# First block, start of attention: gated tiles made before the first head is rotated, first scores issued inside the last projection

## The chip, the cores and the metric

One core of a Trainium2 chip runs the whole program in one launch. The metric is the device time of one execution in microseconds (us); the kernel before takes 1816.42 us, the median of 3 runs (1815.16 to 1818.26). The engines are PE (matrix products), DVE (vector), ACT (activations), POOL (GpSimd) and SP, which only issues DMAs. Each works through its own instruction list in the order written; they meet at semaphores.

## The reference

A sequence of 512 tokens of width 1024 goes through two blocks. The first block has two layers; only its mixer is touched here:

```
n = rmsnorm(h);  u, v_sgu, q, k, v_att = split(n @ w_in)
y_sgu = gelu(u) * (causal(w_s) @ rmsnorm(gelu(v_sgu)) + b_s)      # 4 groups of 128 channels
q, k  = partial rope(q, k)                                         # 4 heads, two maps of 64 each
p     = softmax(mask(q k^T / 8))                                   # per head, map and block of 128 queries
y_att = rmsnorm((p[map 0] - lam * p[map 1]) @ v) * (1 - lambda_init)
h     = h + concat(y_sgu, y_att) @ w_out;   then a convolved feed-forward part
```

The second block (recurrence, compressed and window attention, feed-forward) comes after and is not changed.

## The kernel before, in words

All activations stay on chip, features on the partitions. Every large product is made of three PE products, high part by high part, high by low, low by high (lines 2499 to 2501, `product`), so each weight quarter needs a high part (ACT, line 1089) and a low part (POOL, line 1003, two SBUF inputs), and each activation tile a high part (ACT, `split_hi`, line 1137) and a low part (DVE, `split_lo`, line 1707).

In a layer l the stage of interest runs like this. PE projects the q and k of head 0 (`project(0, 0)`, `project(0, 1)`), forms the four spatial mixing products of the gate (`mix`, line 2695, into four PSUM banks), projects q and k of head 1 (`project(1, 0)`, `project(1, 1)`, 24 products each) and then enters a loop of 21 steps. In step n it issues the two score products of (head n//4, query block n%4), line 2752; from n = 3 the value product of three steps before, line 2761; half of a projection of a later head (12 products); and the transposes of the probabilities of step n - 2, line 2703.

DVE makes, for each group g, the gated tile: `sgu_gate(g)` is a scalar_tensor_tensor from the PSUM bank (line 1914) and a tensor_tensor with u (line 1920); ACT then takes its high part (`sgu_hi(g)`) and DVE its low part (`sgu_lo(g)`). The tiles `tb` are three in a ring, so gate 3 waits for `sgu_lo(0)`. Head 0 is rotated by DVE (`rope(0, j)`, lines 1904, 1905, 1907), from rows that SP has swapped by DMA (line 871) after ACT copied the projection out of PSUM (`qk_out`, line 1213). Heads 1 to 3 are rotated by POOL (lines 1037 to 1040). The first scores wait for both tiles of head 0 (`qk_ready`).

In step n DVE takes the masked maxima of step n's scores (line 1960, negated on line 1966), then turns step n - 1's exponentials into probabilities: reciprocal of the sums (line 1974), the second one multiplied by minus lambda (line 1975), and lines 1979 and 1980 on the tile. ACT makes the exponentials of step n after the maxima (line 1244) and copies the transposed probabilities of step n - 2 to SBUF (line 1254), in this order; line 2761 of the next step reads that copy. In the steps 6, 10, ... DVE also copies a finished head out of PSUM (line 1986).

The order of the gates before: DVE runs gate 0, rope(0, 0), gate 1, rope(0, 1), low part 0 ahead of the loop; gate 2 and low part 1 in step 0, gate 3 and low part 2 in step 1, low part 3 in step 3. ACT takes high parts 0 and 1 ahead of the loop, 2 in step 0 and 3 in step 2. PE issues all of `project(1, 1)` before the scores of step 0.

Of the kernel before, what the change touches and what calls it, by code (L numbers as in the profile page):

```python
# [22 lines left out]
ALU = mybir.AluOpType  # L23
# [3 lines left out]
P = 128  # L27
S = 512
# [452 lines left out]
def build(nc, a):  # L481
    STR = plan()
    BK = bank_plan(STR)
# [5 lines left out]
    with ExitStack() as ctx:  # L489
# [64 lines left out]
        full = [sem(f"full{i}") for i in range(8)]  # L554
# [92 lines left out]
        def emptied(e, key):  # L647

            b, n = BK[key][:2]
            e.wait_ge(free[b], n + 1)  # L650
# [419 lines left out]
        def _(act):  # L1070
# [97 lines left out]
            for l in range(DEPTH):  # L1168
# [42 lines left out]
                def qk_out(t, j):  # L1211

                    act.activation((qT, kT)[j][:, t, :], filled(act, ("qk"[j], l, t))[:, :], ACT.Copy,
                                   scale=0.125 if j == 0 else 1.0).then_inc(freed(("qk"[j], l, t)), 1)
# [7 lines left out]
                def sgu_hi(g):  # L1222
                    k = SPL["sgu", l] + g
                    split_hi(k, tb[:, k % 3, :], x_hi[:, g, :])

                sgu_hi(0)
                ensure(gqk + 3 + LOOK)
                sgu_hi(1)
                qk_out(1, 0)
                ensure(gqk + 4 + LOOK)  # L1230
                for n in range(ATT_STEPS):
                    if (copied := copy_at(n)) is not None:
                        qk_out(*copied)
                    if (tile := tile_at(n)) is not None:
                        ensure(gqk + 2 * tile[0] + tile[1] + 1 + LOOK)
                    if n in OUT_STEPS:
                        ensure(STR["outs", l].g0 + OUT_STEPS[n][0] // 2 + 1 + LOOK)
                    if n < 16:
                        i = n % 4
                        act.wait_ge(max_ready, l * 16 + n + 1)  # L1240
                        for m in range(2):
                            sc = scores[n % 2][:, m, 0:(i + 1) * P]
                            c = 2 * (n % 2) + m
                            act.activation(sc, sc, ACT.Exp, bias=nmx[:, c:c + 1], accum_out=lsum[:, c:c + 1])\
                                .then_inc(exp_ready, 1)
                    if n == 0:
                        sgu_hi(2)
                    if 0 <= n - 2 < 16:
                        v = n - 2
                        i, uv = v % 4, l * 16 + v  # L1250
                        t_ = filled(act, ("T", l, v))
                        if uv >= 2:
                            act.wait_ge(pv_done, uv - 1)
                        act.activation(pT[v % 2][:, 0:(i + 1) * P], t_[:, 0:(i + 1) * P], ACT.Copy)\
                            .then_inc(freed(("T", l, v)), 1)
                    if n >= 6 and (n - 6) % 4 == 0:
                        hd = (n - 6) // 4
                        if hd < HEADS:
                            square(("sub", l), hd, headT[:, hd, :], (freed(("O", l, hd)), BK["O", l, hd][1] + 1))
                    if n == 2:  # L1260
                        sgu_hi(3)
                    if n == 16:
                        emptied(act, ("subsum", l, HEADS - 2))
                        if NRM["sub", l][0] >= 1:
                            act.wait_ge(rstd_ready, NRM["sub", l][0])
                        act.activation(rt[:, 0:NT * (HEADS - 1)], subsum[:, 0:NT * (HEADS - 1)], ACT.Sqrt, bias=eps,
                                       scale=1.0 / P).then_inc(sub_root, 1)
                    if n == 17:
                        for hd in range(HEADS - 1):
                            k = SPL["sub", l] + hd  # L1270
                            split_hi(k, tb[:, k % 3, :], n_hi[:, HT + hd, :])
# [400 lines left out]
        def _(dve):  # L1672
# [185 lines left out]
            for l in range(DEPTH):  # L1858
# [83 lines left out]

                dve.wait_ge(sgub_in, 16)
                sgu_gate(0)
                rope(0, 0)
                sgu_gate(1)
                rope(0, 1)
                sgu_lo(0)
                for n in range(ATT_STEPS):
                    if n - 1 in OUT_AT:  # L1950
                        add_out("outs", OUT_AT.index(n - 1))
# [17 lines left out]
                    if 0 <= v < 16:  # L1969
                        w = (v % 4 + 1) * P  # L1970
                        c = 2 * (v % 2)
                        uv = l * 16 + v
                        dve.wait_ge(exp_ready, 2 * uv + 2)
                        link(dve.reciprocal(rec[:, c:c + 2], lsum[:, c:c + 2]))
                        dve.tensor_tensor(rec[:, c + 1:c + 2], rec[:, c + 1:c + 2], lamneg[:, l:l + 1], ALU.mult)
                        sc = scores[v % 2]
                        if v >= 2:
                            filled(dve, ("T", l, v - 2))
                        link(dve.tensor_scalar(probs[v % 2][:, 0:w], sc[:, 0, 0:w], rec[:, c:c + 1], None, ALU.mult))
                        dve.scalar_tensor_tensor(probs[v % 2][:, 0:w], sc[:, 1, 0:w], rec[:, c + 1:c + 2],  # L1980
                                                 probs[v % 2][:, 0:w], ALU.mult, ALU.add).then_inc(probs_ready, 1)
# [6 lines left out]
                    if n >= 7 and (n - 7) % 4 == 0 and (n - 7) // 4 < HEADS - 1:  # L1988
# [2 lines left out]
                        dve.tensor_copy(subsum[:, hd * NT:hd * NT + NT], ps[4][:, 0:NT])\  # L1991
                            .then_inc(freed(("subsum", l, hd)), 1)
                        emptied(dve, ("subsum", l, hd))
                    if n < 2:
                        sgu_gate(2 + n)
                    if n in (0, 1, 3):
                        sgu_lo(min(1 + n, 3))
                    if n == 17:
                        dve.wait_ge(sub_root, l + 1)
                        dve.reciprocal(rstd[:, 0:(HEADS - 1) * NT], rt[:, 0:(HEADS - 1) * NT]).then_inc(sub_rstd, 1)  # L2000
# [482 lines left out]
        def _(pe):  # L2483
# [175 lines left out]
            for l in range(DEPTH):  # L2659
# [74 lines left out]
                pe.wait_ge(vn_ready, l + 1)  # L2734
                for g in range(HT):
                    mix(g)
                project(1, 0)
                project(1, 1)
                for t in range(NT):
                    emptied(pe, ("va", l, t))  # L2740
                for n in range(ATT_STEPS):
                    if n < 16:
                        hd, i = n // 4, n % 4
                        if i == 0:
                            if hd == 0:
                                pe.wait_ge(qk_ready, 2 * l + 2)
                            else:
                                pe.wait_ge(rope_set, 6 * l + 2 * hd)
                        for m in range(2):
                            out = bank(("S", l, n, m))  # L2750
                            r = slice(64 * m, 64 * m + 64)
                            pe.matmul(out[:, 0:(i + 1) * P], qT[r, hd, i * P:(i + 1) * P], kT[r, hd, 0:(i + 1) * P],
                                      start=True, stop=True).then_inc(full[BK["S", l, n, m][0]], 1)
                    v = n - 3
                    if 0 <= v < 16:
                        hd, i = v // 4, v % 4
                        if i == 0:
                            bank(("O", l, hd))
                        emptied(pe, ("T", l, v))
                        for kt in range(i + 1):  # L2760
                            last = pe.matmul(ps[5][:, i * P:(i + 1) * P], va[:, kt, hd * P:(hd + 1) * P],
                                             pT[v % 2][:, kt * P:(kt + 1) * P], start=(kt == 0), stop=(kt == i))
                        last.then_inc(pv_done, 1)
                    if n == OUT_AT[-1]:
                        out_tile("outs", DT - 1, x_hi, x_lo)
                    if n == OUT_AT[0]:
                        pe.wait_ge(lo_ready, SPL["sgu", l] + HT)
                    if n in (7, 11, 15):
                        head_sums((n - 7) // 4)
                    if (tile := tile_at(n)) is not None:  # L2770
                        project(tile[0], tile[1], (tile[2],))
                    if n == 15:
                        out_tile("outs", 5, x_hi, x_lo, range(0, 2))
                    if n in (15, 16, 17):
                        turn(n - 2)
                    if n == 15:
                        out_tile("outs", 5, x_hi, x_lo, range(2, HT))
                    elif n in OUT_STEPS and n != OUT_AT[-1]:
                        m, k0, k1 = OUT_STEPS[n]
                        out_tile("outs", m, x_hi, x_lo, range(k0, k1))  # L2780
                    if n == 17:
                        pe.wait_ge(sub_rstd, l + 1)
                        for hd in range(HEADS - 1):
                            spread_head(hd)
                    if 0 <= n - 2 < 13:
                        turn(n - 2)
# [454 lines left out]
```

## Time and profile before

| | us |
|---|---|
| runs timed: median (lowest to highest) of 3 | 1816.42 (1815.16 to 1818.26) |
| profiled execution: its own time | 1814.2 |
| its span, first to last instruction | 1812.5 |
| mean granted TensorE clock, share of full speed | 0.994 |

The profile is of one execution. Times in it count from the start of the span. A row of a timeline gives the start, the duration, engine and source line, what is written from what, and in brackets how long the engine was idle before and what ended it. The two layers of the first block pass the stage around 90 to 200 us and 660 to 770 us.

### The profile page before, as it was taken

Reading aid. Unit: us, or ns where it says so; the run is one execution under the profiler, and the core shown is the slowest. Engines: PE = TensorE matmul, PEld = TensorE weight load, DVE = VectorE, ACT = ScalarE, POOL = GpSimd, SP = SyncE. Lnnn points to the kernel's source line nnn. Section 1 sums busy time; section 2 is a strip of 40 time slices with the busy share of each in tenths; the row PEclk is TensorE's granted clock in tenths of the full one; section 3 lists DMA queues with packets and bytes.
Section 4 is the critical chain, followed back from the end, with each engine's and each line's share of the span. In section 5 each row is a group of like instructions: output and inputs, shape, how many; then the busy total and the mean of one; then the engine's idle time right before and its main releaser. Section 6 shows DMA issues by size and latency. Waiting matters only on the chain. (4 is left out here: it accounts for less than half of the span.)

```text
span 1812.5 us, 26067 instructions
## 1 busy us (share of the span) xinstructions
PE 1765.2 (97%) x8977; PEld 1440.3 (79%) x8977; DVE 1122.1 (62%) x1826; ACT 780.8 (43%) x1270; POOL 1037.3 (57%) x1265
## 2 busy tenths in 40 slices
PE   8999999999999999999999999999999999999998
PEld 6876888888888886788888888877666778988886
DVE  4788656566656338766666655644476567655665
ACT  5434543333334335453333333466566663333332
POOL 6574445555465557364555554457311558888885
PEclk9999999999999999999999999999999999999999
DMA  7221224443423221133444332413201112233221
GB/s 253 94 102 50 82 82 151 150 151 115 150 93 117 93 98 54 48 105 112 144 162 148 130 115 82 140 49 118 92 1 48 47 47 94 94 117 114 96 93 47
DMA packets 103206, 184.70 MB, mean 102 GB/s; under 512 B 7322, under 2 KB 67404, under 8 KB 101068
## 3 DMA queue, kind: packets, MB, share of 16 engines
q1 hardware_dynamic: 102940, 183.44, 28.8%
q8 instruction: 54, 0.88, 0.2%
q14 instruction: 36, 0.29, 0.1%
q10 hardware_dynamic: 176, 0.07, 0.0%
HBM read 180.35 MB, written 2.10 MB: 101 GB/s over the span
## 5 line engine op out<-in xcount | busy, mean ns | idle before, releaser
L1003 POOL TENSOR_TENSOR w_lo<-raw,w_hi 128x256 fp32r<-128x256 f32 (+1 forms) x1124 | 911.6, 845 | 751.0 <-ACT w_hi L1089 747.5
L2499 PE MATMUL ps<-n_hi,w_hi 128*128 128x512 f32 (+1 forms) x1320 | 507.1, 384 | 3.9 <-ACT zc L1394 1.8
L2501 PE MATMUL ps<-n_hi,w_lo 128*128 128x512 f32 (+1 forms) x1320 | 501.1, 380 | 0.0
L2500 PE MATMUL ps<-n_lo,w_hi 128*128 128x512 f32 (+1 forms) x1320 | 500.7, 379 | 0.0
L1089 ACT ACTIVATE w_hi<-raw 128x1024 fp32r<-128x1024 f32 (+2 forms) x331 | 307.8, 937 | 359.6 <-PE ps L2501 240.8
L2499 PEld LDWEIGHTS ps<-n_hi,w_hi 128*128 128x128 f32 x1320 | 249.0, 189 | 53.1 <-issue 6.0
L2501 PEld LDWEIGHTS ps<-n_hi,w_lo 128*128 128x128 f32 x1320 | 249.0, 189 | 48.0
L2500 PEld LDWEIGHTS ps<-n_lo,w_hi 128*128 128x128 f32 x1320 | 249.3, 189 | 45.4 <-issue 0.2
L2043 DVE TENSOR_TENSOR ps<-ps,sq 128x512 f32<-128x512 f32 x88 | 61.3, 699 | 179.8 <-PE ps L2501 177.4
L2499 PE MATMUL ps<-x_hi,w_hi 128*128 128x512 f32 x416 | 167.0, 401 | 0.1
L2501 PE MATMUL ps<-x_hi,w_lo 128*128 128x512 f32 x416 | 162.6, 391 | 0.0
L2500 PE MATMUL ps<-x_lo,w_hi 128*128 128x512 f32 x416 | 162.4, 390 | 0.0
L1303 ACT ACTIVATE zc<-ps,cpar 128x512 f32<-128x512 f32 x88 | 68.3, 776 | 197.7 <-DVE ps L2043 197.7
L2064 DVE TENSOR_TENSOR h<-h,ps 128x512 f32<-128x512 f32 x176 | 111.3, 678 | 64.7 <-PE ps L2501 64.7
L2499 PEld LDWEIGHTS ps<-x_hi,w_hi 128*128 128x128 f32 x416 | 78.3, 188 | 22.6 <-DVE h L2064 6.4
L2499 PE MATMUL ps<-w_hi,n_hi 128*128 128x512 f32 x224 | 91.0, 406 | 3.7 <-DVE n_lo L1751 1.5
L2501 PEld LDWEIGHTS ps<-x_hi,w_lo 128*128 128x128 f32 x416 | 78.2, 188 | 16.7
L2500 PEld LDWEIGHTS ps<-x_lo,w_hi 128*128 128x128 f32 x416 | 78.3, 188 | 14.7
L2501 PE MATMUL ps<-w_hi,n_lo 128*128 128x512 f32 x224 | 87.4, 390 | 0.0
L2500 PE MATMUL ps<-w_lo,n_hi 128*128 128x512 f32 x224 | 87.4, 390 | 0.0
L2499 PE MATMUL ps<-w_hi,x_hi 128*128 128x512 f32 x224 | 87.2, 389 | 0.0
L2500 PE MATMUL ps<-w_lo,x_hi 128*128 128x512 f32 x224 | 87.2, 389 | 0.0
(359 smaller groups left out, 2668.5 us busy)
## 6 DMA issues: line engine op xcount, KB each, us to landing
raw<-in_w_up SPq DMA_DIRECT2D x44, 1024.0 KB, 6.9
raw<-in_w_ff SPq DMA_DIRECT2D x32, 1024.0 KB, 6.6
raw<-in_w_in SPq DMA_DIRECT2D x26, 1024.0 KB, 6.1
zb<-in_ada_w SPq DMA_DIRECT2D x16, 1536.0 KB, 8.3
raw<-in_w_down SPq DMA_DIRECT2D x44, 512.0 KB, 3.9
raw<-in_w_out SPq DMA_DIRECT2D x12, 1024.0 KB, 6.1
raw<-in_w_in SPq DMA_DIRECT2D x4, 512.0 KB, 8.2
za<-in_x SPq DMA_DIRECT2D x4, 512.0 KB, 6.1
```

The lines of the kernel that those rows point to most:

```text
L1003: last = pool.tensor_tensor(part[0], part[1], part[2], ALU.subtract)
L1089: act.activation(split_quarter(st.kind, w_hi, g % 4, q), source(st, q), ACT.Copy).then_inc(whi_ready, 1)
L1303: act.activation(rb[t], ps[t][:, :], ACT.Identity, bias=cpar[:, 4 * t + 3:4 * t + 4], scale=cpar[:, 4 * t + 2:4 * t + 3]).then_inc(conv_be ...
L2043: dve.tensor_tensor(ps[t][:, :], ps[t][:, :], factor, ALU.mult).then_inc(up_scaled, 1)
L2064: dve.tensor_tensor(h[:, m, :], h[:, m, :], ps[4 + m % 4][:, :], ALU.add)\
L2499: pe.matmul(out, l_hi, r_hi, start=start, stop=False)
L2500: pe.matmul(out, l_hi, r_lo, start=False, stop=False)
L2501: return pe.matmul(out, l_lo, r_hi, start=False, stop=stop)
```

## The change

On DVE gates 1 and 2 and low part 0 move ahead of both rotations of head 0; gate 3 moves to step 0, and low parts 1, 2, 3 are taken in steps 0, 1, 2. On ACT high part 2 moves ahead of the loop, before `qk_out(1, 0)`, and high part 3 to step 0. On PE the score products become a function, and those of step 0 are issued between the two halves of `project(1, 1)`. The multiplication by minus lambda takes lambda as a per-partition scalar of a tensor_scalar in place of a second tensor.

```
@@ ACT @@
                 sgu_hi(1)
+                sgu_hi(2)
                 qk_out(1, 0)
...
                     if n == 0:
-                        sgu_hi(2)
+                        sgu_hi(3)
...
-                    if n == 2:
-                        sgu_hi(3)
@@ DVE @@
                 sgu_gate(0)
+                sgu_gate(1)
+                sgu_lo(0)
+                sgu_gate(2)
                 rope(0, 0)
-                sgu_gate(1)
                 rope(0, 1)
-                sgu_lo(0)
...
-                        dve.tensor_tensor(rec[:, c + 1:c + 2], rec[:, c + 1:c + 2], lamneg[:, l:l + 1], ALU.mult)
+                        dve.tensor_scalar(rec[:, c + 1:c + 2], rec[:, c + 1:c + 2], lamneg[:, l:l + 1], None, ALU.mult)
...
-                    if n < 2:
-                        sgu_gate(2 + n)
-                    if n in (0, 1, 3):
-                        sgu_lo(min(1 + n, 3))
+                    if n == 0:
+                        sgu_gate(3)
+                    if n < 3:
+                        sgu_lo(1 + n)
@@ PE @@
+                def scores_of(n):
+                    hd, i = n // 4, n % 4
...
                 project(1, 0)
-                project(1, 1)
+                project(1, 1, (0,))
                 for t in range(NT):
                     emptied(pe, ("va", l, t))
+                scores_of(0)
+                project(1, 1, (1,))
                 for n in range(ATT_STEPS):
-                    if n < 16:
...
+                    if 0 < n < 16:
+                        scores_of(n)
```

## Rows read from the trace of the kernel before

**Rows 1.** The page: busy time, share and count of the engines.
```profile
PE 1765.2 (97%) x8977; PEld 1440.3 (79%) x8977; DVE 1122.1 (62%) x1826; ACT 780.8 (43%) x1270; POOL 1037.3 (57%) x1265
```

**Rows 2.** PE's waits over the span: us in total, times, longest.
```profile
PE ps L2761 <- ACT zy L1254: 6.6, 2, 3.5
...
PE ps L2761 <- DVE zb L1986: 2.0, 2, 1.0
```

**Rows 3.** Timeline of PE, layer 0: start, duration, line, [idle before <- releaser].
```profile
105.79 0.39 PE L2499 MATMUL ps<-n_hi,w_hi 128*128 128x512 f32 x1
...
108.60 0.49 PE L2752 MATMUL ps<-zb 64*128 64x128 f32 x4
...
111.97 0.70 PE L2752 MATMUL ps<-zb 64*128 64x256 f32 x4
...
123.70 0.46 PE L2761 MATMUL ps<-zy,zc 128*128 128x128 f32 x2 [3.09 <-ACT zy L1254]
```

**Rows 4.** Timeline of PE, layer 1.
```profile
677.12 0.39 PE L2499 MATMUL ps<-n_hi,w_hi 128*128 128x512 f32 x1
...
683.30 0.70 PE L2752 MATMUL ps<-zb 64*128 64x256 f32 x4
...
695.45 0.77 PE L2761 MATMUL ps<-zy,zc 128*128 128x128 f32 x2 [3.51 <-ACT zy L1254]
```

**Rows 5.** Windows: length, busy us (instructions) by engine, PE clock, DMA, GB/s.
```profile
124.60:127.90 3.30, 3.30 (x10) 2.52 (x9) 2.79 (x7) 0.98 (x3) 2.66 (x3) 0.50 0.01 2
165.40:168.80 3.40, 3.40 (x15) 2.44 (x13) 1.76 (x9) 1.07 (x3) 0.00 (x0) 0.52 0.00 0
694.60:701.40 6.80, 5.95 (x16) 4.68 (x16) 5.86 (x12) 2.75 (x8) 3.80 (x3) 0.50 0.00 1
```

**Rows 6.** Timeline of DVE, layer 0.
```profile
95.25 0.75 DVE L1914 SCALAR_TENSOR_TENSOR tb<-ps,cols,zd 128x512 f32<-128x512 f32 x1 [0.61 <-PE ps L2695]
...
100.90 0.95 DVE L1904 TENSOR_TENSOR sq<-swapped,rotF 128x512 f32<-128x512 f32 x1 [4.17 <-DMA swapped<-zb]
...
105.80 0.69 DVE L1907 TENSOR_TENSOR zb<-zb,sq 128x512 f32<-128x512 f32 x1
...
109.13 0.29 DVE L1960 CUSTOM_DVE_ANT_0 zy<-ps,const 128x128 f32<-128x128 f32 x1 [2.04 <-PE ps L2752]
...
113.28 0.41 DVE L1960 CUSTOM_DVE_ANT_0 zy<-ps,const 128x256 f32<-128x256 f32 x1
...
121.89 0.17 DVE L1966 TENSOR_SCALAR small<-small 128x2 f32<-128x2 f32 x1
...
124.48 0.69 DVE L1960 CUSTOM_DVE_ANT_0 zy<-ps,const 128x512 f32<-128x512 f32 x1
```

**Rows 7.** Timeline of DVE, layer 1.
```profile
666.58 0.75 DVE L1914 SCALAR_TENSOR_TENSOR tb<-ps,cols,zd 128x512 f32<-128x512 f32 x1 [24.50 <-PE ps L2695]
...
684.91 0.41 DVE L1960 CUSTOM_DVE_ANT_0 zy<-ps,const 128x256 f32<-128x256 f32 x1
...
693.58 0.23 DVE L1966 TENSOR_SCALAR small<-small 128x2 f32<-128x2 f32 x1
```

**Rows 8.** Groups of DVE by line, 95 to 125 us: busy us, mean ns | idle before.
```profile
L1707 DVE TENSOR_TENSOR x_lo<-tb,x_hi 128x512 fp32r<-128x512 f32 x3 | 4.2, 1401 | 0.0
L1920 DVE TENSOR_TENSOR tb<-tb,za 128x512 f32<-128x512 f32 x4 | 4.2, 1041 | 0.1
L1914 DVE SCALAR_TENSOR_TENSOR tb<-ps,cols,zd 128x512 f32<-128x512 f32 x4 | 3.0, 745 | 0.6 <-PE ps L2695 0.6
```

**Rows 9.** Line 1975 over the span: ns min/median/max, first and last start.
```profile
L1975 DVE TENSOR_TENSOR small<-small x32: 158/552/1269, 114.6 to 757.7; 128x1 f32<-128x1 f32 x32
```

**Rows 10.** Timeline of DVE near the end of the span.
```profile
1789.83 0.15 DVE L2452 TENSOR_SCALAR ms<-small 128x1 f32<-128x1 f32 x1
```

**Rows 11.** Timelines of POOL, in layer 1 and near the end.
```profile
669.81 3.77 POOL L1003 TENSOR_TENSOR w_lo<-raw,w_hi 128x256 fp32r<-128x256 f32 x4 [5.17 <-ACT w_hi L1089]
...
1784.99 5.62 POOL L1003 TENSOR_TENSOR w_lo<-raw,w_hi 128x256 fp32r<-128x256 f32 x8 [5.19 <-ACT w_hi L1089]
```

More of the change, by code:

```diff
@@ L2736, in _ @@
                     mix(g)
+                def scores_of(n):
+                    hd, i = n // 4, n % 4
+                    if i == 0:
+                        if hd == 0:
+                            pe.wait_ge(qk_ready, 2 * l + 2)
+                        else:
+                            pe.wait_ge(rope_set, 6 * l + 2 * hd)
+                    for m in range(2):
+                        out = bank(("S", l, n, m))
+                        r = slice(64 * m, 64 * m + 64)
+                        pe.matmul(out[:, 0:(i + 1) * P], qT[r, hd, i * P:(i + 1) * P], kT[r, hd, 0:(i + 1) * P],
+                                  start=True, stop=True).then_inc(full[BK["S", l, n, m][0]], 1)
                 project(1, 0)
-                project(1, 1)
+                project(1, 1, (0,))
                 for t in range(NT):
                     emptied(pe, ("va", l, t))
+                scores_of(0)
+                project(1, 1, (1,))
                 for n in range(ATT_STEPS):
-                    if n < 16:
[L2743 to L2753, printed above, removed]
+                    if 0 < n < 16:
+                        scores_of(n)
                     v = n - 3
```

## The prediction, written before the changed kernel was run

> **What bounds the kernel now.** I read the page first: PE is busy 97% of the span [rows 1], so a change pays only where PE waits or runs slowly. The list of PE's waits then names the place: line 2761 waits 6.6 us in two waits for ACT's line 1254, 3.5 us the longest, and 2.0 us in two waits for DVE's line 1986 [rows 2]. PE's timelines put the two long waits into step 3 of each layer, at the first value product of all, 3.09 us before 123.70 [rows 3] and 3.51 us before 695.45 [rows 4]. The granted clock by windows comes next: behind both waits TensorE is at 0.50, its 1.2 GHz level, for 3.3 us in layer 0 and for 6.8 us in layer 1; a third stretch at 0.52 follows at 165.40, in layer 0 alone [rows 5].
>
> Last comes what ACT waits for. ACT copies the first transposed probabilities only behind the exponentials of step 2, and those need that step's maxima, which DVE negates at 121.89 to 122.06 [rows 6] and 693.58 to 693.81 [rows 7]. From there to the value product it is 1.64 us in both layers. So DVE is late: had the maxima ended at 118.97 and 690.30, no wait would be left. DVE had spare time just ahead: idle 4.17 us for the swapped rows and 2.04 us for the first scores in layer 0 [rows 6].
>
> **DVE, part by part.** The change adds and removes no gate, only places. A gate costs 0.745 + 1.041 = 1.79 us, a low part 1.40 us on average [rows 8].
>
> Ahead of the rotations now stand three gates and a low part, 3 x 1.79 + 1.40 = 6.8 us, from 95.25 to about 102.0 [rows 6]. The swapped rows are there from 100.9, so the rotation starts about 1.1 us later than before. The two rotations took, with one gate between them, from 100.90 to 106.49; without the gate 3.8 us. They end near 105.8 in layer 0 and, from 666.58 [rows 7], near 677.2 in layer 1.
>
> PE reaches the middle of the last projection at 105.79 [rows 3] and 677.12 [rows 4]: its first scores come just in time or wait a little. PE's wait for `qk_ready` is new at this place, and behind it stand twelve products and everything after. Small overlaps between DVE instructions shorten my sum, instructions held by POOL lengthen it; I take 0.3 us of waiting per layer, bounds 0 and 2.5 (below, third rival).
>
> The maxima of step 0 then start 108.60 - 105.79 = 2.8 us earlier, at about 106.3. Behind them DVE has gate 3 and low part 1, 3.2 us, and is free near 110.5. The scores of step 1 stay at 111.97, since the second half of the projection only changes sides; with the 0.53 us from scores to maxima of step 0 (108.60 to 109.13) and 0.2 for a wider tile, the maxima of step 1 start near 112.7, 0.6 us earlier than at 113.28 [rows 3, 6]. In layer 1 that is 683.30 + 0.73 against 684.91, 0.9 us [rows 4, 7].
>
> Between the maxima of step 1 and step 2 stood gate 3 and low part 2; now the low part alone, 1.79 us less. Line 1975 as a tensor_scalar saves 0.4 us more (below). Sum: the maxima of step 2 come 0.6 + 1.8 + 0.4 = 2.8 us earlier in layer 0, 3.1 in layer 1; wanted were 3.09 and 3.51. Left are 0.3 and 0.4 us of the two waits.
>
> **What is late next.** Low part 3, formerly in step 3 behind all of that step, now stands between the maxima of steps 2 and 3. From one to the next DVE has the probabilities (122.06 to 124.48, 2.4 us [rows 6], less 0.4), the low part 1.4, two maxima of 0.69 and their negation 0.17: 4.9 us; the exponentials and the copy of the wider tile, an estimate, 0.3 longer than the 1.64. PE's step took 3.37 us from 108.60 to 111.97 [rows 3], and about 0.5 more with the first value product and transpose, 3.9. So the second value product would wait 1.3 us. That sum uses layer 0's held instructions; nothing held, low part and probabilities take some 1.3 us less and the wait is 0. I take 0.9 per layer, bounds 0 and 2.
>
> **Line 1975.** With two SBUF inputs of one element per partition it takes 158 ns at best and 552 in the median [rows 9]: the rest is a hold by POOL. No row shows a one-element tensor_scalar with a pointer beside a busy POOL. The nearest is line 2452, one element with a constant, 0.15 us at 1789.83 [rows 10], inside POOL's 5.62 us from 1784.99 [rows 11]. I take 0.15 and thus 0.4 saved per step. The bounds are 0 (the hold goes over to line 1979) and 1.0 us at either of line 2761's short waits for line 1986, which end a chain that line 1975 stands in [rows 2]. I take 0.4 at each, 0.8 together; elsewhere PE doesn't wait for it.
>
> The Trainium skill, SBUF — State Buffer, section Who interferes with whom, says that a vector instruction with two SBUF inputs contends with a GpSimd instruction that reads SBUF, and that a tensor_scalar can take a two-port mode and contend as well. Line 1975's rows agree with the first half; line 2452 was not held, against the second, though its operand is a constant. If the second half holds here, the saving is 0 and the time 1.6 us later than my sum.
>
> **ACT, POOL, SP.** High part 2 stands ahead of `qk_out(1, 0)`. Gate 2 is done near 102 and 673, and that copy can't begin before the projection ends, 2.8 us ahead of the middle of the next one, at 103.0 and 674.3 [rows 3, 4]: it costs nothing, and up to 1 us per us if gate 2 is later. No DMA is added; the four per tile that swap head 1's rows follow the copies. The q tile's come sooner, since the copy no longer stands behind a late high part 1; the k tile's later by the length of step 0's scores, 0.4 us. POOL's rotations of head 1 are wanted at step 4, some 15 us on. Their loads don't move. High part 3 in step 0 stands behind the exponentials and finds its gate done.
>
> **The sum.** Waits 3.09 + 3.51 = 6.6 us. Clock: 3.30 x 0.5 = 1.65 and, of 6.8 us, the 5.95 in which PE was busy, x 0.5 = 2.98 [rows 5]; together 4.6. That is 11.2, less 0.6 + 0.7 + 1.8 = 3.1 of waits that remain, plus 0.8 from line 1975: 8.9 us. The stretch at 165.40 (3.4 us at 0.52, 1.6 lost) follows a wait of some 1 us and has no twin in layer 1; my 0.9 us waits might be followed by such a stretch, or that one might go. I count one as before, and keep 1.6 either way. What follows is bound by PE and moves up with it. So 1814.2 - 8.9 = 1805.3 for the profiled execution. The median lies 2.2 us above that execution: 1807.5.
>
> **Rivals.**
> First, the wait moves on: the second value product waits 2 us in each layer and a slow stretch of 1.65 follows both. Speaks for it: DVE has no idle time there and low part 3 comes on top. Against: half of the tensor_tensors would have to be held. The sum falls by 2.2 + 3.3 to 3.4, 1813.
> Second, the change doesn't do what it says: the maxima of step 2 stay where they were, because DVE's work from step 1 on is held by POOL for longer, as the rotations of head 1 now run against it. Then only line 1975's 0.8 is left, 1815.6. Against: 1.8 us of work leave that stretch.
> Third, slower: the rotations of head 0 end late and PE stands at the first scores. The place is `qk_ready`; each us costs one, and after waits over 3 us the clock fell twice, 2.3 us on average. The gain per layer is 5.6, so it decides from 3.3 us late. Three gates, a low part and two rotations hold ten two-input instructions, but POOL has one quarter there, 3.77 us in four instructions [rows 11], which bounds the lateness near 2.5 us. With 4.5 us late the kernel would take 1816.4 + 2 x (4.5 + 2.3 - 5.6), 1819 and more with the waits behind.
>
> **How the numbers follow.** A measurement of this kernel tells about 0.2%, 3.6 us, from no change. Forecast 0.60, its own range 1804 to 1811; all waits gone and the stretch at 165.40 with them, 1803, 0.06; first rival 0.20, two thirds of it beyond 3.6 us, since the waits may be nearer 1.5; second 0.09; third 0.05. Faster 0.82, same 0.12, slower 0.06. The range of 8 in 10 takes in the better case and the first rival: 1803 to 1813.5.
>
> **What would show it.** In the changed profile the waits of line 2761 for line 1254 should fall from 6.6 us to about 2.5, now partly in step 4; the first scores should start near 106 and 677 with under 1 us ahead of them; the maxima of step 2 should end near 119.2 and 690.7; the windows behind the first value product should be at full clock; line 1975's median should be near 0.15 us. I am wrong if line 2752 waits for over 2 us, if step 2's maxima end later than 120.5 and 692, or if slow stretches stand behind the second value products.

## The result, and the profile of the changed kernel

The changed kernel takes 1801.63 us (median of 6 runs, 1799.75 to 1803.29); the kernel before, run beside it on the same chip, 1815.67 (6 runs, 1812.34 to 1818.26). The ratio is 0.9924, with a 95% interval of 0.9911 to 0.9937: 13.8 us faster by that ratio. The forecast was 1807.5, with a range of 1803.0 to 1813.5: the direction was right, the gain too small by more than the range allowed. A later comparison gave a ratio of 0.9932 (experiment 5).

The page first: PE is still what bounds the kernel, at 98%; it is busy 3.1 us less than in [rows 1], with the same number of instructions.

```profile
PE 1762.1 (98%) x8977; PEld 1437.4 (80%) x8977; DVE 1123.2 (62%) x1826; ACT 780.5 (43%) x1270; POOL 1033.7 (57%) x1265
```

PE's waits over the span (us in total, times, longest), the rows that answer to [rows 2]; the value product is line 2766 now, ACT's copy line 1255:

```profile
PE ps L2766 <- ACT zy L1255: 2.2, 2, 1.1
...
PE ps L2766 <- DVE zb L1986: 0.7, 2, 0.3
```

So 6.6 became 2.2 and 2.0 became 0.7. PE's timeline of layer 0 shows where (start, duration, line, idle before and its releaser):

```profile
104.94 0.49 PE L2747 MATMUL ps<-zb 64*128 64x128 f32 x4
...
111.02 0.70 PE L2747 MATMUL ps<-zb 64*128 64x256 f32 x4
...
118.54 1.13 PE L2747 MATMUL ps<-zb 64*128 64x512 f32 x4
119.59 0.49 PE L2766 MATMUL ps<-zy,zc 128*128 128x128 f32 x2
...
124.55 0.71 PE L2766 MATMUL ps<-zy,zc 128*128 128x128 f32 x4 [1.09 <-ACT zy L1255]
...
157.50 0.49 PE L2766 MATMUL ps<-zy,zc 128*128 128x128 f32 x2 [0.35 <-DVE zb L1986]
```

Line 2747 is the scores. Those of step 0, at 104.94, stand inside the last projection and wait for nothing. The first value product, 3.09 us late in [rows 3], follows the scores of step 3 without a gap at 119.59. What is left is the second value product, in step 4, with 1.09 us. Layer 1 is the same:

```profile
670.21 0.49 PE L2747 MATMUL ps<-zb 64*128 64x128 f32 x4
...
684.88 0.49 PE L2766 MATMUL ps<-zy,zc 128*128 128x128 f32 x2
...
689.82 0.71 PE L2766 MATMUL ps<-zy,zc 128*128 128x128 f32 x4 [1.07 <-ACT zy L1255]
...
722.77 0.49 PE L2766 MATMUL ps<-zy,zc 128*128 128x128 f32 x2 [0.34 <-DVE zb L1986]
```

The windows that answer to [rows 5] (length, busy us by engine, then the granted clock, third from the end) are behind the same products, and at full clock, all four:

```profile
125.20:128.60 3.40, 3.40 (x18) 2.65 (x18) 3.22 (x9) 1.81 (x6) 3.32 (x4) 1.00 0.10 19
158.00:161.40 3.40, 3.15 (x20) 2.45 (x20) 2.77 (x11) 2.00 (x6) 0.00 (x0) 1.00 0.00 0
...
690.50:693.90 3.40, 3.40 (x20) 2.63 (x18) 3.07 (x3) 1.70 (x6) 3.32 (x3) 1.00 0.10 19
723.00:726.40 3.40, 3.13 (x20) 2.42 (x21) 2.77 (x11) 2.00 (x6) 0.00 (x0) 1.00 0.00 0
```

DVE's timeline of layer 0, against [rows 6]:

```profile
94.30 0.75 DVE L1913 SCALAR_TENSOR_TENSOR tb<-ps,cols,zd 128x512 f32<-128x512 f32 x1 [0.62 <-PE ps L2695]
...
97.08 0.68 DVE L1706 TENSOR_TENSOR x_lo<-tb,x_hi 128x512 fp32r<-128x512 f32 x1
...
99.77 0.99 DVE L1903 TENSOR_TENSOR sq<-swapped,rotF 128x512 f32<-128x512 f32 x1 [0.16 <-DMA swapped<-zb]
...
103.87 0.69 DVE L1906 TENSOR_TENSOR zb<-zb,sq 128x512 f32<-128x512 f32 x1
105.46 0.29 DVE L1960 CUSTOM_DVE_ANT_0 zy<-ps,const 128x128 f32<-128x128 f32 x1 [0.90 <-PE ps L2747]
...
111.75 0.42 DVE L1960 CUSTOM_DVE_ANT_0 zy<-ps,const 128x256 f32<-128x256 f32 x1 [1.02 <-PE ps L2747]
...
117.56 0.17 DVE L1966 TENSOR_SCALAR small<-small 128x2 f32<-128x2 f32 x1
...
119.95 1.22 DVE L1706 TENSOR_TENSOR x_lo<-tb,x_hi 128x512 fp32r<-128x512 f32 x1
...
122.50 0.17 DVE L1966 TENSOR_SCALAR small<-small 128x2 f32<-128x2 f32 x1
```

The 4.17 us that DVE stood idle for the swapped rows are 0.16: three gates and a low part fill that hole. Step 2's maxima end at 117.73, 4.3 us earlier than in [rows 6]. Of that, 0.95 lies ahead of the change: the first mixing product began at 94.05 before and at 93.10 now, and over the ten profiles, in code that no edit touches, it began between 93.10 and 94.11. Low part 3 (119.95) now stands ahead of step 3's maxima, which end at 122.67, and these are what the second value product waits for.

**Where the time went.** Call a layer's stage the stretch from its first mixing product (line 2695) to the start of the last row of its head-sum products (line 2728).

| | before | changed | difference |
|---|---|---|---|
| stage, layer 0 (us) | 103.45 | 97.34 | -6.1 |
| stage, layer 1 | 103.62 | 97.32 | -6.3 |
| from stage 0 to stage 1 | 467.9 | 467.9 | 0 |
| from stage 1 to the end | 1043.5 | 1043.6 | +0.1 |
| profiled execution | 1814.2 | 1801.04 | -13.2 |

All of it lies in the two stages, but for the 0.95 at the start. There, waits for ACT's copy fell by 4.4, for line 1986 by 1.3, for line 2728's input by 0.5, and the stretches at half clock of [rows 5] cost 1.65 + 1.6 + 2.98 = 6.2: 12.4 of the 12.4. In these two profiles half of the gain is waits and half is clock.

That split hangs on how many slow stretches one profile happens to hold, and the kernel before has one profile. An estimate over all timed executions comes from the mean granted clock on record for each: beside experiment 5 it was 0.9936 over 13 executions of the kernel before and 0.9960 over 6 of the changed one. One minus the clock, times the span, gives 11.6 and 7.2 us; of the 11.8 us between the mean times, some 4.4 would then be clock and 7.4 the rest.

### The profile page after: what moved, and what is told of

Read it like the earlier page. It is cut to its first block, busy times and chain, and to the rows that moved or that the text cites. A ratio compares the mean times of both kernels' runs of the same rounds, so it can differ in the third digit from the quotient of the medians.

```text
span 1799.3 us, 26069 instructions
## 1 busy us (share of the span) xinstructions
PE 1762.1 (98%) x8977; PEld 1437.4 (80%) x8977; DVE 1123.2 (62%) x1826; ACT 780.5 (43%) x1270; POOL 1033.7 (57%) x1265
## 4 chain that ended last, share of the span: by engine, by line
PE 90%; DVE 5%; POOL 2%; issue 1%; ACT 1%; DMA 0%; DVEq 0%; POOLq 0%; SPq 0%; ACTq 0%
PE ps L2499 27%; PE ps L2501 27%; PE ps L2500 27%; POOL w_lo L1003 1%; PE ps L3067 1%; PE ps L3110 1%; DVE zy L1960 1%; PE ps L3087 1%; PE ps L2766 1%; PE ps L2747 1%; DVE zy L1980 1%; DVE zy L1979 1%; PE ps L2548 0%; PE ps L2703 0%; PE ps L2695 0%
```

## The experiments

Two parts of the change are independent of each other, line 1975 and the order, and the order has three parts: DVE's gates, DVE's low parts and PE's scores. Experiment 1 has line 1975 alone, 2 the order alone, 3 and 4 the scores apart from the rest, and 6 to 8 move single gates and low parts further; ACT's high parts follow the gates and were not tried apart. "Stages" is the sum of both, 207.1 us before and 194.7 after.

**1. Line 1975 alone**, on the kernel before:

```
-dve.tensor_tensor(rec[:, c + 1:c + 2], rec[:, c + 1:c + 2], lamneg[:, l:l + 1], ALU.mult)
+dve.tensor_scalar(rec[:, c + 1:c + 2], rec[:, c + 1:c + 2], lamneg[:, l:l + 1], None, ALU.mult)
```

> The kernel before with the one-element multiplication of line 1975 as a tensor_scalar, nothing else. Theory A (a one-element tensor_scalar with a pointer isn't held by POOL): line 1975's median falls from 552 ns to about 0.2 us; the two short waits of the value product for line 1986 fall from 1.0 to about 0.35 us each, the two long ones from 3.1 and 3.5 to about 2.7 and 3.1; the slow stretches behind the long waits stay; 2.1 us less, about 1813.5. Theory B (it is held as well, or the hold goes over to the next instruction): no change of the waits, 1815.7. Open in both: whether the slow stretch at 165 us is still there; without it another 1.6 us less.

1807.31 us (6 runs), ratio 0.9968 [0.9956, 0.998]; stages 199.6. In this profile, whose execution (1804.51) was the fastest of the six, the one line takes 7.5 us out of the stages; by the ratio it is 5.8. Theory A is right in its mechanism and far too small: it said 2.1 us, and that the slow stretches behind the long waits stay. PE's waits in layer 0 and in layer 1 (the two are windows of one kernel's trace):

```profile
PE ps L2761 <- ACT zy L1254: 2.6, 2, 1.9
...
PE ps L2761 <- DVE zb L1986: 0.3, 1, 0.3
...
PE ps L2761 <- ACT zy L1254: 2.7, 1, 2.7
...
PE ps L2761 <- DVE zb L1986: 0.3, 1, 0.3
```

The waits for the copy fall from 6.6 to 5.3, those for line 1986 from 2.0 to 0.7, and of the stretches at half clock one is left (behind the 2.7 us wait of layer 1), where before there were four of some 3.4 us, the 6.8 us of layer 1 counted as two. By the estimate above, over all executions, clock is 1.9 of 6.0 us, less than in this profile. The instruction itself, over the span (ns, least, median, greatest):

```profile
L1975 DVE TENSOR_SCALAR small<-small x32: 212/214/216, 114.4 to 749.9; 128x1 f32<-128x1 f32 x32
```

Thirty-two times within 4 ns, where [rows 9] had 158/552/1269: with one SBUF tensor and a pointer, one element long, POOL does not hold it. POOL was at work beside 18 of the 32. In the kernel before it was at work beside 19, and those took 500 to 1269 ns; the other 13 took 158 to 160. It was forecast at 0.15 and is 0.21, but the hold was worth more than its median.

**2. The order alone**: the changed kernel with the line of experiment 1 put back.

> The changed kernel with line 1975 as a tensor_tensor again. Theory A: the waits for line 1986 come back to 1.0 us each (+1.3), the waits of the second value product grow from 1.1 to about 1.5 (+0.8): 1803.7, and 1805.4 if a slow stretch follows the waits for line 1986 again. Theory B: the reordering alone makes the whole gain, 1801.6.

1809.69 us (12 runs), ratio 0.9976 [0.9964, 0.9988]; stages 202.9. Theory B is out, and theory A's 1803.7 is well below the time: the second value product waits as it said, but the first waits too. The profiled execution, 1814.97, is near the slowest of the twelve. PE's timeline of layer 0:

```profile
120.89 0.46 PE L2766 MATMUL ps<-zy,zc 128*128 128x128 f32 x2 [0.97 <-ACT zy L1255]
...
126.42 1.06 PE L2766 MATMUL ps<-zy,zc 128*128 128x128 f32 x4 [1.66 <-ACT zy L1255]
...
161.81 0.49 PE L2766 MATMUL ps<-zy,zc 128*128 128x128 f32 x2 [1.02 <-DVE zb L1986]
```

and the windows behind the second and the third of them, at 0.55 and 0.64 of the clock on average, each filled in the main by a stretch at half clock:

```profile
127.00:130.40 3.40, 3.40 (x11) 2.74 (x10) 3.09 (x10) 1.68 (x5) 2.68 (x5) 0.55 0.10 19
...
163.20:166.60 3.40, 3.40 (x16) 2.51 (x15) 2.10 (x7) 1.91 (x5) 0.00 (x0) 0.64 0.03 5
```

This is the kernel that comes nearest to the prediction's first rival: 2.6 us of these waits are left per layer, the longer of the two has moved to the second value product, and in layer 0, though not in layer 1, a slow stretch stands behind it and another behind the wait for line 1986. Line 1975 carries about half of the change (0.9968 of the 0.9932 measured for both), the order the rest. The two make 0.9968 x 0.9976 = 0.9944, inside the interval of experiment 5 for the whole and just above that of the first comparison (0.9911 to 0.9937); in the stages they make 11.7 of the 12.4 us. Their own intervals are too wide to tell whether the two are worth more together than apart.

**3. The scores of step 0 behind the whole projection**: the changed kernel with `project(1, 1)` undivided and `scores_of(0)` after it.

```
-project(1, 1, (0,))
+project(1, 1)
...
-project(1, 1, (1,))
```

> The changed kernel with the first scores behind the whole of the last projection again; DVE, ACT and line 1975 as changed. Theory A (DVE needs the first scores 2.8 us earlier to have gate 3 and low part 1 done before the scores of step 1): the maxima of step 1 start some 1.7 us later than in the changed kernel, the first value product waits 1.5 us in each layer, the second about 1.3: 3.4 us more, 1805, up to 1808.3 with slow stretches behind. Theory C (taking gate 2 out of the loop was enough, the place of the scores does nothing): 1801.6.

1802.36 us (5 runs), ratio 0.9937 [0.9924, 0.9949]; stages 196.0, 1.3 us above the changed kernel's. The first value product waits 1.09 again, the second 0.60 in place of 1.09, in each layer; nothing is slow. Theory A has the direction, at less than half of its 3.4 us. Moving the scores into the projection is worth 0.65 us per layer, too little to see in the time.

**4. The scores alone**: the kernel before with PE's part of the change only.

> The kernel before with the first scores inside the last projection; the order on DVE and ACT and line 1975 as before. Theory A: in layer 0 PE waits about 0.7 us at the first scores for the rotation, and the maxima of step 1 come only 0.6 to 0.9 us earlier, since gate 2, low part 1, gate 3 and low part 2 all still stand in the loop; the first value product still waits 2 to 2.7 us and the clock still falls behind it: 1 to 2 us less, 1814. Theory D (the earlier scores alone let DVE start 2.8 us sooner and close the wait): 1805.

1812.56 us (11 runs), ratio 0.9995 [0.9986, 1.0004]: no change, where theory A said 1 to 2 us. Stages 203.5 in the profile, 3.6 less than before, with one slow stretch in place of four: PE's waits are no shorter in sum, so that difference is clock, and the times of all executions do not show it. Without DVE's order the first scores wait 0.79 for the rotation in layer 0, and the first value products 2.27 and 1.97, the second 1.23 and 1.07. Behind waits as long as these the clock stayed up:

```profile
125.00:128.40 3.40, 2.46 (x14) 1.72 (x13) 2.85 (x9) 1.55 (x5) 2.82 (x3) 1.00 0.01 2
129.50:132.90 3.40, 3.40 (x19) 2.54 (x17) 3.22 (x11) 1.83 (x6) 2.69 (x4) 1.00 0.10 19
...
732.60:736.00 3.40, 3.40 (x13) 2.21 (x12) 1.65 (x4) 1.62 (x5) 0.00 (x0) 0.53 0.00 0
```

and it fell in layer 1 (732.60), behind a wait of 1.03 us for line 1986.

**5. The changed kernel again**, with a second profile:

> The changed kernel once more, beside e5 and e6 on the same chip, with a second profile: stages of 97.3 us each if no slow stretch falls into them; about 0.7% less than the kernel before. Whether slow stretches in the stages are chance: with waits of 1.1 us in step 4, up to two may show, 1.65 us each.

1802.21 us (6 runs), ratio 0.9932 [0.9916, 0.9949]; stages 194.75, the waits 1.09 and 1.07 once more, nothing slow in the stages. From stage 1 to the end it took 1046.4 where the first profile took 1043.6: that is the part of the kernel that the change does not touch.

**6. Low part 3 back in step 3**, since it stands ahead of the maxima that the second value product waits for:

```
-if n < 3:
-    sgu_lo(1 + n)
+if n in (0, 1, 3):
+    sgu_lo(min(1 + n, 3))
```

> The changed kernel with low part 3 in step 3 again, behind that step's probabilities. Theory A (the second value product waits 1.1 us in each layer because low part 3, 1.2 us, stands ahead of the maxima of step 3): that wait falls to 0.4 us or less in each layer, the two stages from 194.7 to about 193 us; 1.5 to 2.2 us less than the changed kernel. Theory E (the low part only moves and the third value product then waits as long): the same time as the changed kernel.

1801.6 us (6 runs), ratio 0.9933 [0.9916, 0.995]; stages 194.8: nothing gained. PE's waits in layer 0 and in layer 1 (two windows of one trace):

```profile
PE ps L2703 <- DVE more L1991: 0.8, 2, 0.4
PE ps L2766 <- ACT zy L1255: 0.5, 1, 0.5
...
PE ps L2703 <- DVE more L1991: 1.3, 2, 0.9
PE ps L2766 <- ACT zy L1255: 0.7, 1, 0.7
```

In layer 0 theory A comes in part: the second value product waits 0.6 less, the transposes of line 2703 0.15 more, and the stage is 0.4 us shorter. In layer 1 the value product waits 0.4 less and the transposes 0.66 more, behind probabilities that the low part now delays, and the stage is 0.6 us longer. In sum it is theory E, at the transposes in place of the third value product.

**7. All four gates ahead of the rotations**: gate 3 taken there too and not in step 0.

> The changed kernel with gate 3 too ahead of the rotations of head 0. Theory A (the rotations end with about 0.4 to 0.6 us to spare, and each further us is paid by PE at the first scores): PE waits 1.0 to 1.4 us at the first scores in each layer, the wait of 1.1 us at the second value product stays; stages 194.7 to about 197 us, 2.4 us more than the changed kernel. Theory F (DVE has the same work in sum and pays the time back later, at the second value product): no change.

1803.8 us (8 runs), ratio 0.9947 [0.9927, 0.9966]; stages 196.35, 1.7 more than the changed kernel's. PE in layer 0:

```profile
106.21 0.49 PE L2746 MATMUL ps<-zb 64*128 64x128 f32 x4 [1.00 <-DVE zb L1906]
...
125.58 0.71 PE L2765 MATMUL ps<-zy,zc 128*128 128x128 f32 x4 [0.63 <-ACT zy L1255]
```

Here the first scores wait, 1.00 us, as theory A said, and 0.46 of it comes back at the second value product, which theory A had left out. The hole ahead of the swapped rows holds three gates and a low part and no more.

**8. Low part 2 in step 0, low part 3 in step 1**, into the 1.02 us for which DVE still stands idle before step 1's maxima (111.75 above):

```
-if n < 3:
-    sgu_lo(1 + n)
+if n < 2:
+    sgu_lo(1 + 2 * n)
+if n == 0:
+    sgu_lo(2)
```

> The changed kernel with low part 2 moved from step 1 to step 0, behind low part 1, and low part 3 from step 2 to step 1. Theory A (DVE's idle time before step 1's maxima, 1.02 us in layer 0 of the changed kernel, is what is left to use): step 1's maxima start 0.7 us later (low part 2 takes about 1.7 us), step 2's as much later, step 3's 0.5 us earlier; the second value product's wait falls from 1.1 to about 0.5 us per layer, the first value product gets a wait of 0.3 or less, and the two stages take 194 us or somewhat less in all against 194.7; the time is within 0.2% of the changed kernel's. Theory B (what DVE loses at one place it loses at the next): the first value product waits 0.6 us or more in each layer, the second up to 0.5, and the stages take 195 to 196 us. Under neither does a stretch at half clock come back inside the stages unless a wait exceeds 1 us.

1800.81 us (6 runs), ratio 0.9939 [0.9922, 0.9956]; stages 194.4. Layer 0:

```profile
119.87 0.46 PE L2768 MATMUL ps<-zy,zc 128*128 128x128 f32 x2 [0.16 <-ACT zy L1255]
...
124.41 0.71 PE L2768 MATMUL ps<-zy,zc 128*128 128x128 f32 x4 [0.69 <-ACT zy L1255]
```

0.4 us less of the one wait, 0.16 more of the other: theory A by direction, at 0.2 us in the stage of layer 0 and 0.05 in that of layer 1. It can't be told from the changed kernel in the time. None of the three further orders (experiments 6 to 8) gave a gain that the time shows.

## Why the prediction was wrong

The mechanism was right: DVE's idle time takes gates, the maxima of step 2 come earlier, PE's wait goes and the clock with it. No rival happened; the case nearest to the outcome, 1803 with the stretch at 165.40 gone, had been given a chance of 0.06. The sum was 8.9 us and the profiled execution gained 13.2. Term by term:

| term of the sum | forecast (us) | measured |
|---|---|---|
| waits for the copy, before | 6.6 | 6.6 |
| slow stretches behind them | 4.6 | 4.6 |
| waits that remain: first scores | -0.6 | 0 |
| first value product | -0.7 | 0 |
| second value product | -1.8 | -2.2 |
| line 1975, at the waits for line 1986 | +0.8 | +1.3 |
| slow stretch at 165.40 | 0 | +1.6 |
| head-sum products (line 2728) | - | +0.5 |
| start of the stage of layer 0, not the change's | - | +0.95 |
| behind the stage of layer 1 | - | -0.1 |
| sum | 8.9 | 13.2 |

The forecast of 1807.5 missed the median by 5.9 us: 4.3 by the profiled execution and 1.6 by the 2.2 us that were added to it. Those came from three runs of the kernel before; the changed kernel's median lies 0.6 us above its profiled execution. The result lies 1.4 us below the range, so without that carried-over offset it would have been inside, with the terms below as wrong as they are.

**The step that failed first is "I count one as before, and keep 1.6 either way".** The prediction saw that the stretch at 165.40 followed a wait of some 1 us, and it forecast that very wait 0.4 shorter; yet it let the stretch stay, for its own remaining waits' sake. The wait fell to 0.35 and the stretch went, in experiment 1 by line 1975 alone; and no stretch followed the remaining waits of 1.09 and 1.07. Over the profiles, a wait of 1.02 or 1.03 us for line 1986 was followed by such a stretch in three stages of six (layer 0 of the kernel before and of experiment 2, layer 1 of experiment 4); a wait of 0.36 or less in none of the fourteen others (both layers of the changed kernel twice, and of experiments 1, 3, 6, 7 and 8). That ties the stretch to this wait; it doesn't make the wait the whole cause. What decides between the three and the other three no run here shows, and of eleven waits of 0.96 to 1.09 us elsewhere in the stages, for ACT's copy or for the rotations, none had such a stretch behind it before the next wait.

**Line 1975 was under-sized**, with a known mechanism. The chain that the wait for line 1986 ends, before and changed, in DVE's timeline of layer 0:

```profile
160.03 0.59 DVE L1975 TENSOR_TENSOR small<-small 128x1 f32<-128x1 f32 x1
160.55 0.89 DVE L1979 TENSOR_SCALAR zy<-zy,small 128x256 f32<-128x256 f32 x1
161.48 0.83 DVE L1980 SCALAR_TENSOR_TENSOR zy<-zy,small 128x256 f32<-128x256 f32 x1
162.23 0.68 DVE L1986 COPY zb<-ps 128x512 f32<-128x512 f32 x1
```

```profile
155.24 0.21 DVE L1975 TENSOR_SCALAR small<-small 128x1 f32<-128x1 f32 x1
155.37 0.60 DVE L1979 TENSOR_SCALAR zy<-zy,small 128x256 f32<-128x256 f32 x1
156.01 0.83 DVE L1980 SCALAR_TENSOR_TENSOR zy<-zy,small 128x256 f32<-128x256 f32 x1
156.76 0.68 DVE L1986 COPY zb<-ps 128x512 f32<-128x512 f32 x1
```

The line gives 0.38, and line 1979 behind it 0.29 more: before, it starts 0.02 us ahead of one of POOL's instructions (160.57), now 0.29 into one (155.08). Together that is 0.67, which is what the wait lost (1.02 to 0.35). Inside the path to step 2's maxima the same pair gave more again: in layer 1 lines 1975, 1979 and 1980 of step 1 took 0.58 + 1.37 + 1.29 before and 0.21 + 0.52 + 0.73 now. That the hold "goes over to line 1979" was a bound of the prediction, and it happens too: summed over the 32, line 1975 went from 17.8 to 6.9 us, line 1979 from 18.1 to 21.3; with the order as before (experiment 1) to 21.0. It is the size that experiment 1 shows best: forecast 0.8 at two waits and 0.4 inside each path, alone worth 7.5 us of that profile's stages, of which 3.1 are waits and the rest is clock.

The Trainium skill's page SBUF — State Buffer, section Who interferes with whom, which the prediction weighed, says that a tensor_scalar can contend as well, when its operands meet certain conditions. With one element per partition this one was never held (212 to 217 ns, 32 times), so the later time that the prediction worked out for that case did not come. For the wider line 1979 the trace agrees: in the changed kernel its 128x256 took 345 ns where POOL stood idle, 0.60 us at 155.37 and 1.21 at 117.96, beside POOL's work.

**The remaining waits were sized from the wrong average.** Three gates and a low part were put at 6.8 us and took 5.3 (94.30 to 99.61): the means of [rows 8] run over 95 to 125 us, most of it beside a busy POOL, while ahead of the rotations POOL was idle half of the time and the low part took 0.68, not 1.40. The windows of the changed kernel (POOL's busy us before the clock) show both stretches, the gates and the way from step 1's maxima to step 2's:

```profile
94.30:99.60 5.30, 5.30 (x36) 4.81 (x35) 5.20 (x7) 2.10 (x3) 2.72 (x4) 1.00 0.83 331
...
111.70:117.80 6.10, 6.10 (x28) 4.38 (x27) 5.75 (x16) 2.68 (x7) 6.02 (x8) 1.00 0.33 101
```

So the rotations began with the swapped rows, ended at 104.56, and the first scores at 104.94 found them done. From step 1's maxima to the end of step 2's it was the other way: gate 3 had taken 2.4 us there in layer 0, held, and not 1.79; with line 1975 the stretch fell by 2.8 and 3.1, where 2.2 was forecast. That cleared the first value product. The second, forecast at 0.9 a layer, waits 1.09 and 1.07: from the end of step 2's maxima to the end of step 3's DVE took 4.94 us in layer 0 (117.73 to 122.67), as the prediction's sum of 4.9 had it, and what the prediction took off for the case that nothing is held was not there.

**Points that held.** Step 1's maxima came 0.58 and 0.74 us earlier against the start of the stage, forecast 0.6 and 0.9. High part 2 ahead of `qk_out(1, 0)`, the swaps of head 1 and the ring of tiles cost nothing. The rest of the kernel moved up unchanged, with its own scatter: from stage 1 to the end the ten profiles take 1040.5 to 1049.0 us, in code that none of the edits touches, and the stretches at half clock there, without the last one at the very end, add up to between 1.7 and 10.2 us lost. That scatter is why experiments 3, 5, 6 and 8 can be ranked by their waits and not by their times.

The stages' 12.4 us are 0.68% of 1814.2, which is the ratio 0.9932 of experiment 5; the first comparison's 0.9924 lies within the interval of that one.

## What to carry to other kernels

Take durations of an engine that another holds from the very stretch to which the work moves, not from an average over the stage. A one-element instruction with two SBUF inputs in a serial chain is worth rewriting with a pointer operand before anything is reordered: here, beside a busy POOL, it was one line, and half of the gain. When a wait is followed by time at half clock, count that time to the wait, for short waits too, and drop it from the sum when the wait shrinks to a third. Such stretches come and go between runs of one kernel, so read their share from more than one profile.

## What was not expected of the hardware

Waits of 1.02 or 1.03 us on PE for line 1986 were followed by a stretch at half clock in three cases of six, while eleven waits of 0.96 to 1.09 us for other things were not, nor waits of 2.27 and 1.97 us (experiment 4) and 1.85 us (experiment 1). A one-element tensor_scalar with a pointer took 212 to 217 ns in all its 32 places, while the one with two elements (line 1966) was still held, up to 693 ns in the changed kernel. Time at half clock moved the profiled stages as much as the waits themselves: some 1.6 us for each stretch (6.2 over four), four in the two stages before and none in either profile of the changed kernel.
